# Hybrid attention layer on 8 cores: convolution tapped in PSUM, key loads halved, weight slabs moved between slots

## What was changed

- The convolution no longer copies its inputs to SBUF. `c_gate` is PSUM times the squared `rstd` (into SBUF), the product with `x_in` is written back over its own PSUM bank, the three taps read PSUM, and the gate is scaled in its own PSUM bank. The banks of the late slabs are held until they are tapped, and `CONV_BANKS` is another order. The taps of channel tile 1 are left to `attend`.
- `project` splits one weight slab less (`AHEAD` 10 instead of 11); `attend` splits it first. The last three slabs of `attend`, the output projection's, are split on ScalarE and GpSimd at slots 31, 39, 47 instead of 7, 15, 23. `DIVIDE_SLOTS` are 2, 3, 4 of a head instead of 0, 2, 4.
- `neg_max`, from which the two parts of the shift are taken, lies in PSUM instead of SBUF.
- The keys of a head are loaded in two halves of 1024 positions with a semaphore each, each half as soon as the scores that use its place are done; `q_b` is loaded with the wide keys; the loads of the output projection's raw slabs are spread over the heads.
- The memsets of `q_b`, `q_c` and `shift` go from GpSimd to VectorE.

```diff
@@ -100,9 +100,10 @@
 RAW = 6
 PLACES = 4
 EARLY_CONV = 5
+CONV_BANKS = (3, 4, 5, 3, 2, 4, 6)
 SLAB = C * VC // 2
 
-AHEAD = FIRST_CONV + EARLY_CONV + PLACES - 2
+AHEAD = FIRST_CONV + EARLY_CONV + 1
 ATTEND_AHEAD = FIRST_O + PLACES - 1
 
 
@@ -204,53 +205,69 @@
 class Conv:
 
 
-    def __init__(self, nc, m, k):
-        self.nc, self.k = nc, k
-        self.c_gate = m.sb("c_gate", [P, 2, W])
-        self.x_in = m.sb("x_in", [P, 2, W])
-        self.b_gate = m.sb("b_gate", [P, 2, Q])
-        self.prod = m.sb("prod", [P, W])
+    STEPS = TAPS + 1
+
+    def __init__(self, nc, m, k, psum):
+        self.nc, self.k, self.psum = nc, k, psum
+        self.c_gate = m.sb("c_gate", [P, W])
         self.mixed = m.sb("conv_mixed", [P, Q])
         self.w = m.sb("w_conv", [P, TAPS, KT])
         self.rstd = m.sb("rstd_own", [P, W])
+        self.rstd_sq = m.sb("rstd_own_squared", [P, W])
         self.scaled = m.sem("conv_scaled")
         self.step = m.sem("conv_step")
 
-    STEPS = 2 + TAPS
-
-    def scale(self, dve, n, bank):
+    def bank(self, n):
+
+        return (KV_OUT + KT + n) % RING if n < EARLY_CONV else CONV_BANKS[n - EARLY_CONV]
+
+    def product(self, n):
+        return self.psum[:, self.bank(n), 0:W]
+
+    def scale(self, dve, n):
 
         i, part = n // 3, n % 3
-        if i >= 2:
-            dve.wait_ge(self.step, self.STEPS * (i - 1))
-        to = (self.c_gate, self.x_in, self.b_gate)[part]
-        lo = HALO if part == 2 else 0
-        self.nc.vector.tensor_tensor(to[:, i % 2, :], bank[:, lo:W], self.rstd[:, lo:W], ALU.mult).then_inc(self.scaled, 1)
-
-    def convolve(self, dve, i, steps=range(STEPS)):
+        v, bank = self.nc.vector, self.product(n)
+        if part == 0:
+            if i >= 1:
+                dve.wait_ge(self.scaled, 3 * i - 1)
+            v.tensor_tensor(self.c_gate[:, :], bank, self.rstd_sq[:, :], ALU.mult).then_inc(self.scaled, 1)
+        elif part == 1:
+            dve.wait_ge(self.scaled, 3 * i + 1)
+            v.tensor_tensor(bank, bank, self.c_gate[:, :], ALU.mult).then_inc(self.scaled, 1)
+        else:
+            gate = bank[:, HALO:W]
+            v.tensor_tensor(gate, gate, self.rstd[:, HALO:W], ALU.mult).then_inc(self.scaled, 1)
+
+    def convolve(self, dve, i, back):
         v, done = self.nc.vector, self.STEPS * i
-        for step in steps:
-            back = step - 1
-            if step == 0:
-                dve.wait_ge(self.scaled, 3 * i + 3)
-                if i >= 1:
-                    dve.wait_ge(self.step, done)
-                v.tensor_tensor(self.prod[:, :], self.c_gate[:, i % 2, :], self.x_in[:, i % 2, :],
-                                ALU.mult).then_inc(self.step, 1)
-            elif back < TAPS:
-
-                weight = self.w[:, TAPS - 1 - back, i:i + 1]
-                seen = self.prod[:, HALO - back:HALO - back + Q]
-                dve.wait_ge(self.step, done + step)
-                if back == 0:
-                    v.tensor_scalar(self.mixed[:, :], seen, weight, None, ALU.mult).then_inc(self.step, 1)
-                else:
-                    v.scalar_tensor_tensor(self.mixed[:, :], seen, weight, self.mixed[:, :], ALU.mult,
-                                           ALU.add).then_inc(self.step, 1)
+        dve.wait_ge(self.scaled, 3 * i + (3 if back == TAPS else 2))
+        if done + back > 0:
+            dve.wait_ge(self.step, done + back)
+        if back < TAPS:
+
+            weight = self.w[:, TAPS - 1 - back, i:i + 1]
+            seen = self.product(3 * i + 1)[:, HALO - back:HALO - back + Q]
+            if back == 0:
+                v.tensor_scalar(self.mixed[:, :], seen, weight, None, ALU.mult).then_inc(self.step, 1)
             else:
-                dve.wait_ge(self.step, done + step)
-                v.tensor_tensor(self.k["y"][:, i, :], self.b_gate[:, i % 2, :], self.mixed[:, :],
-                                ALU.mult).then_inc(self.step, 1)
+                v.scalar_tensor_tensor(self.mixed[:, :], seen, weight, self.mixed[:, :], ALU.mult,
+                                       ALU.add).then_inc(self.step, 1)
+        else:
+            v.tensor_tensor(self.k["y"][:, i, :], self.product(3 * i + 2)[:, HALO:W], self.mixed[:, :],
+                            ALU.mult).then_inc(self.step, 1)
+
+    def released(self, pe, n):
+
+        i, part = n // 3, n % 3
+        if part == 0:
+            pe.wait_ge(self.scaled, n + 1)
+        else:
+            pe.wait_ge(self.step, self.STEPS * i + (TAPS if part == 1 else TAPS + 1))
+
+    def last_in(self, bank, end):
+
+        return max(n for n in range(end) if self.bank(n) == bank)
 
 
 
@@ -769,9 +786,12 @@
                     split_value(key)
                 elif key[0] == "conv":
                     dve.wait_ge(projected, n + 1)
-                    conv.scale(dve, key[1], ring_bank(n))
-                    if key[1] % 3 == 2 and key[1] + 1 < EARLY_CONV:
-                        conv.convolve(dve, key[1] // 3)
+                    if key[1] == 0:
+                        dve.wait_ge(rstd_copied, 2)
+                    conv.scale(dve, key[1])
+                    if key[1] % 3 == 2:
+                        for back in range(conv.STEPS):
+                            conv.convolve(dve, key[1] // 3, back)
                 else:
                     scale_key(key)
                 if j + 1 < CHUNKS:
@@ -785,8 +805,10 @@
                 if key == ("k", last, 2):
                     cumulate()
                 if key == ("k", last, KT - 1):
+                    gate_lows()
                     dve.wait_ge(rstd_copied, 1)
-                    gate_lows()
+                    v.tensor_tensor(conv.rstd_sq[:, :], conv.rstd[:, :], conv.rstd[:, :],
+                                    ALU.mult).then_inc(rstd_copied, 1)
                 if key == ("q", 0):
                     dve.wait_ge(own_copied, 1)
                     v.tensor_copy(slabs.own_x()[1], x_lo[:, own_slot, :, own_cols].bitcast(F32))
@@ -823,7 +845,7 @@
     LAST_ALONE = 4
     P_RING, SPLIT_RING = 4, 6
     KEYS = 3
-    DIVIDE_SLOTS = (0, 2, 4)
+    DIVIDE_SLOTS = (2, 3, 4)
     first = FIRST_CONV + EARLY_CONV
     LATE_CONV = CONV_SLABS - EARLY_CONV
     own_slabs = range(AHEAD, ATTEND_AHEAD)
@@ -837,8 +859,8 @@
 
         return min(PIECES * (slot + FIRST_LEAD + 1), len(pieces))
 
-    CONV_BANKS = (2, 3, 4, 5, 2, 4, 6)
-    SLAB_SLOTS = (GROUPS - 1, 2 * GROUPS - 1, 3 * GROUPS - 1)
+    SLAB_SLOTS = (4 * GROUPS - 1, 5 * GROUPS - 1, 6 * GROUPS - 1)
+    RAW_O = {0: (0, 1), 1: (1, 2), 2: (2, 3), 3: (3, 4), 4: (4, 6)}
 
     RSTD_SLOTS, NORM_SLOTS = (23, 31, 39), (48, 50, 52, 55)
 
@@ -869,7 +891,6 @@
         p_lo = m.sb("p_lo", [P, SPLIT_RING, PAIR, Q], F32R)
         run_max = m.sb("run_max", [P, PAIR, Q])
         top = m.sb("top", [P, Q])
-        neg_max = m.sb("neg_max", [P, SPREAD])
         shift = m.sb("shift", [P, SPREAD, ROWS], F32R)
         sums = m.sb("sums", [P, Q])
         num, den, rden = k["num"], k["den"], k["rden"]
@@ -883,7 +904,7 @@
         shift_zeroed = m.sem("shift_zeroed")
         values_set = m.sem("values_set")
         ones_set = m.sem("ones_set")
-        keys_loaded = m.sems("keys_loaded", KEYS)
+        keys_loaded = [m.sems(f"keys_loaded_{half}_", KEYS) for half in ("low", "high")]
         wide_loaded = m.sems("wide_loaded", 2)
         v_loaded = m.sems("v_loaded", 2)
         gain_loaded = m.sem("gain_out_loaded")
@@ -919,14 +940,12 @@
         oT_ps = psum[:, SUM_BANK, 0:Q]
         turn_ps = psum[:, 7, 0:SPREAD * P].rearrange("p (s n) -> p s n", s=SPREAD)
         shift_ps = psum[:, 7, 0:Q]
+        neg_max = psum[:, 7, SPREAD * P:SPREAD * P + SPREAD]
         mix_sum_ps = psum[:, 7, 0:Q]
 
         def score_ps(n):
 
             return psum[:, PAIR * (1 + n % 2):PAIR * (2 + n % 2), 0:Q]
-
-        def conv_ps(n):
-            return psum[:, CONV_BANKS[n], 0:W]
 
         @block.sync
         def _(sp):
@@ -936,31 +955,37 @@
             def stored(src, rows):
                 return src[:, rows, :].rearrange("u r n -> r u n")
 
-            def load_keys(h):
-                s = h % KEYS
-                rows = slice(HD * h, HD * (h + 1))
+            def own_gates(h):
+                return d["gate_rows"][2:4, h:h + 1, SEQ - Q:SEQ].rearrange("r h t -> (r h) t")
+
+            def load_half(h, half):
+
+                s, rows, cols = h % KEYS, slice(HD * h, HD * (h + 1)), slice(SEQ // 2 * half, SEQ // 2 * (half + 1))
                 if h >= KEYS:
-                    sp.wait_ge(scored, GROUPS * (h - KEYS + 1))
-                f_own = d["gate_rows"][2:4, h:h + 1, SEQ - Q:SEQ].rearrange("r h t -> (r h) t")
-                f_key = d["gate_rows"][0:2, h:h + 1, :].rearrange("r h t -> (r h) t")
-                if h < KEYS:
-
-                    sp.dma_start(k_b[SHIFT:ONE_ROW, s, :].bitcast(F32), d["one_rows"]).then_inc(keys_loaded[s], DMA)
```

(105 more changed lines are left out.)

## What the kernel has to compute

```python
def reference(x, g_mix, w_in, b_f, w_conv, g_conv_out, g_attn_out, w_o,
              g_ffn, w_up, w_ffn_conv, w_down, g_final):
    ...
        h = rmsnorm(x, g_mix[l])
        z = h @ w_in[l]                       # 3*512 + 3*512 + 8 columns
        gb, gc, xc = z[..., :o1], z[..., o1:o2], z[..., o2:o3]
        q, k, v, f_logit = ...                # 8 heads of 64
        y_conv = gb * causal_dwconv(gc * xc, w_conv[l])     # 3 taps, 512 channels
        log_f = jax.nn.log_sigmoid((f_logit + b_f[l]).astype(jnp.float32))
        y_attn = fox_attention(q, k, v, log_f)              # q.k/8 + F[t] - F[s], causal softmax
        mix = jnp.concatenate([rmsnorm(y_conv, g_conv_out[l]),
                               rmsnorm(y_attn, g_attn_out[l])], axis=-1)
        x = x + mix @ w_o[l]
        h = rmsnorm(x, g_ffn[l])
        u = causal_dwconv(h @ w_up[l], w_ffn_conv[l])
        a, g = u[..., :D_FF], u[..., D_FF:]
        x = x + (jax.nn.silu(g) * a) @ w_down[l]
    return rmsnorm(x, g_final)
```

## The kernel as it stood

| | us |
|---|---|
| median of 3 runs | 603.08 |
| lowest, highest | 600.86, 605.54 |
| the profiled execution | 599.93 |
| its span, slowest core (cores 592.0 to 598.1) | 598.1 |

### One profiled run, no edit

The page is one execution under the profiler, slowest core; times in us unless marked ns, Lnnn a source line. Parts: engine busy times, 40 slices in busy tenths (PEclk is TensorE's granted clock), DMA queues, the critical chain, the costliest instruction groups (busy, mean ns, idle before and its releaser), DMA issues. The chain is left out here.

```text
span 598.1 us, 10949 instructions; the slowest of 8 cores (592.0 to 598.1 us)
## 1 busy us (share of the span) xinstructions
PE 571.2 (95%) x4254; PEld 544.4 (91%) x4254; DVE 366.9 (61%) x589; ACT 307.2 (51%) x499; POOL 274.6 (46%) x168
## 2 busy tenths in 40 slices
PE   6999999999999988988979999999999999999995
PEld 5799799899998987988979899999999999999995
DVE  2564865565814655778787977587555545554553
ACT  5826044045142623168947688587645455545432
POOL 3941030030007877247535464688655655565401
PEclk9999999999999998999979999999999999999997
DMA  8675442533565797999876990483955544554001
GB/s 230 199 209 180 150 165 109 170 125 128 150 239 157 191 230 175 211 283 210 195 170 147 241 261 2 150 286 113 328 192 207 209 140 180 213 192 160 2 1 71
DMA packets 50443, 104.22 MB, mean 174 GB/s; under 512 B 5404, under 2 KB 25532, under 8 KB 50236
## 3 DMA queue, kind: packets, MB, share of 16 engines
q1 hardware_dynamic: 50104, 103.26, 58.1%
q10 hardware_dynamic: 288, 0.27, 0.1%
HBM read 84.32 MB, written 19.19 MB: 173 GB/s over the span
## 5 line engine op out<-in xcount | busy, mean ns | idle before, releaser
L201 POOL TENSOR_TENSOR w_lo<-w_raw,w_hi 128x1024 fp32r<-128x1024 f32 (+1 forms) x72 | 174.0, 2428 | 131.8 <-ACT w_hi L194 123.7
L194 ACT ACTIVATE w_hi<-w_raw 128x1024 fp32r<-128x1024 f32 (+1 forms) x72 | 75.3, 1057 | 55.2 <-PE psum L86 46.1
L84 PE MATMUL psum<-h_hi,w_hi 128*128 128x258 f32 x352 | 100.1, 284 | 0.0
L86 PE MATMUL psum<-h_hi,w_lo 128*128 128x258 f32 x352 | 99.6, 283 | 0.0
L85 PE MATMUL psum<-h_lo,w_hi 128*128 128x258 f32 x352 | 99.2, 282 | 0.0
L1035 POOL TENSOR_TENSOR p_lo<-p_sb,p_hi 128x516 fp32r<-128x516 f32 x37 | 49.2, 1334 | 55.6 <-ACT p_hi L1176 55.2
L84 PE MATMUL psum<-w_hi,x_hi 128*128 128x260 f32 x256 | 73.1, 286 | 0.0
L86 PE MATMUL psum<-w_hi,x_lo 128*128 128x260 f32 x256 | 72.3, 283 | 0.0
L85 PE MATMUL psum<-w_lo,x_hi 128*128 128x260 f32 x256 | 72.0, 281 | 0.0
L85 PEld LDWEIGHTS psum<-h_lo,w_hi 128*128 128x128 f32 x352 | 66.8, 190 | 0.0
L84 PEld LDWEIGHTS psum<-h_hi,w_hi 128*128 128x128 f32 x352 | 66.6, 189 | 0.0
(11 more groups left out here) (197 smaller groups left out, 1559.9 us busy)
## 6 DMA issues: line engine op xcount, KB each, us to landing
w_raw<-in_w_up SPq DMA_DIRECT2D x44, 512.0 KB, 6.0
dn_raw<-in_w_down SPq DMA_DIRECT2D x22, 512.0 KB, 4.5
v_d<-v_st SPq DMA_DIRECT2D x16, 512.0 KB, 2.8
w_raw<-in_w_own SPq DMA_DIRECT2D x16, 512.0 KB, 7.2
v_h<-v_d SPq DMA_DIRECT2D x8, 1024.0 KB, 8.7
x_raw<-in_x_chunks SPq DMA_DIRECT2D x15, 512.0 KB, 6.8
k_hi_d<-k_hi SPq DMA_DIRECT2D x16, 256.0 KB, 2.3
k_lo_d<-k_lo SPq DMA_DIRECT2D x16, 256.0 KB, 3.3
```

Source lines behind the costliest of these rows:

```text
L84: nc.tensor.matmul(out, l_hi, r_hi, start=start and n == 0, stop=False)
L86: last = nc.tensor.matmul(out, l_lo, r_hi, start=False, stop=stop and n == len(parts) - 1)
L194: self.nc.scalar.activation(hi, raw, ACT.Copy).then_inc(self.hi_ready, 1)
L201: self.nc.gpsimd.tensor_tensor(lo, raw, hi.bitcast(F32), ALU.subtract).then_inc(self.split, 1)
```

## Measured

Run time stayed within half a per cent, up by 0.32%.

| | before | after |
|---|---|---|
| median of 20 runs | 603.18 us | 604.98 us |
| ratio of the runs, 95% interval | | 1.0032 (1.0016 to 1.0047) |
| span of the profiled execution, slowest core | 598.1 us | 603.4 us |
| cores' spans in it | 592.0 to 598.1 us | 589.3 to 603.4 us |

The change makes the kernel 0.3% slower, about 2 us; 595.5 us was forecast, with a range of 590 to 601.5, and 604.98 lies above it.

What follows compares the result with a forecast made beforehand. TensorE was taken to bound the kernel, 571.2 of 598.1 us busy, stopping for VectorE where the change acts. About 11 us removed, less added split costs, gave about 8 us net from 603: 595.5 us, range 590 to 601.5.

Steps and rivals of the forecast that it cites:

- VectorE's operations on SBUF stretch beside a weight split on GpSimd, and those on PSUM don't: Convolution and division on VectorE: beside a split an SBUF product took 2.67 us, not 0.43; PSUM operations kept 0.43.
- The waits for the running maximum and the shift go: First scores on TensorE: about 2.7 us of wait in the first slots and 3 us at the divisions go.
- the shift's 2.2 us: TensorE's wait for the shift, listed at 2.1 us; reading it from PSUM was to give about 1 us.
- The clock's part: Lost clock after those waits: perhaps 1.5 us back in the first slots, 2 us at the divisions on the slowest core.
- The join of the blocks gives 1.3 us: Between the blocks: VectorE ends the first block soon after TensorE, removing about 1.3 of 2.4 us.
- One weight slab is split at the head of the attention block: Head of the second block: one added slab split, for which TensorE may wait about 0.6 us.
- The slab splits at the later slots stretch SBUF operations: Slots 31, 39, 47: low parts, reciprocals and normalisation each stretch by up to 2 us, about 2 to 3 in sum.
- The forecast way to a slower kernel: Slots 31 to 47: three waits of 3 to 4 us, clock falling after each, about 608 us; over 1% slower 0.04.
- The keys' halves and the moved loads remove no wait that the rows show: Loads of the attention heads: halved keys and moved loads were given no gain, and no cost was listed.

## Review

### Why the prediction was wrong

**The main cause.** In this kernel's attention heads the loads became the next bound. TensorE's waits for VectorE fell from 9.0 to 4.4 us a core, and its waits for loads rose from 0.7 to 7.2 us. Two moves of the output projection's weight slabs of 0.5 MB did most of it, on top of heads that ask for their loads sooner. (A slot is one of the 64 steps, of two key tiles each, in which this block works.)

- *The loads of six slabs, earlier asked for in one go behind those of the first heads, were spread over the heads.* From 265 to 350 us the queue then moved 19.4 MB instead of 17.8 MB, and its share went from 90% to 102%, while in the 20 us before (245 to 265 us) the DMA share fell from 1.04 to 0.80. With those six loads alone put back early the changed kernel took 599.85 us, ratio 0.9950 (0.9928 to 0.9973), so the spread loads cost 5 us and turn a gain of 0.5% into a loss of 0.3%.
- *The last of the three slab splits went from slot 23 to slot 47 of 64.* SyncE asks for its loads in program order and stands at a slab load until that split has freed the buffer. The last head's wide keys stand behind this load: they are asked for 5.5 us after the scores that free their place, on every core, instead of 0.0 us. Slots 47 to 63 take 28.7 us instead of 23.9 (waits for loads 3.0 us instead of 0.3, waits for VectorE 0.7 instead of none, a granted clock of 0.94 instead of 0.99). Every run that kept the later splits has it: 5.4 to 5.5 us of delay and 27.6 to 29.0 us for these slots, also where the queue stood nearly idle just before. This is read from the traces; no run moved the split alone.
- *A quicker VectorE lets the heads ask for the same bytes sooner.* With all loads in their old order and only the other changes kept the kernel took 604.53 us, no gain, as the waits for loads rose to 5.6 us a core: 2.9 at the first scores of head 3, which the heads reached some 3 us sooner, and 1.9 behind slot 47. That the pauses of VectorE were what the queue had caught up in is argued from this and not shown: the queue's share was 92% there, hardly more than before.

**Step by step.**

- *VectorE's operations on SBUF stretch beside a weight split on GpSimd, and those on PSUM don't.* Right. The convolution's product went from 2.67 to 0.44 us, the parts of the shift from up to 1.06 to 0.16 us, the division of 86 columns from 4.18 to 0.25 us; the product and the division no longer meet a split, so the test is another operation, one input in PSUM and one in SBUF, which took 0.43 us beside a split. By the Trainium skill, "SBUF — State Buffer", section "Who interferes with whom", a VectorE instruction with two inputs in SBUF contends with a GpSimd one that reads SBUF, and with at most one it doesn't, outside its faster modes. The trace agrees: two SBUF inputs beside a split, 2.67 us; one in PSUM and one in SBUF beside a split, 0.43 us.
- *The waits for the running maximum and the shift go, about 7 us on the slowest core and less on others.* The direction was right, the size a little high. On the mean core they fell by 4.6 us (9.0 to 4.4); the shift's 2.2 us went whole, where 1 us was forecast. The clock's part, some 3.5 us, came early and was lost late: in the 19 us from 226 us on the granted clock rose from a mean of 0.86 to 0.99, worth 2.4 us, and 1.5 us went again behind slot 47. Over the whole span its mean over the cores was 0.985 before and 0.986 after.
- *The join of the blocks gives 1.3 us.* It gave 0.8 (2.1 to 1.3).
- *One weight slab is split at the head of the attention block, TensorE waits 0.6 us.* It waited 0.5 us.
- *The slab splits at the later slots stretch SBUF operations, 2 to 3 us.* Single operations did stretch (a normalisation of 128 x 258 took 1.03 us beside the last split and 0.48 at its shortest, though the kernel before has one of 1.21), but no wait of TensorE longer than 1.5 us for the running maximum or the shift is left. The forecast way to a slower kernel, three long waits for VectorE there, did not come about. What the later slots cost came another way, through the load that waits for the last split; the prediction has no term for it.
- *The keys' halves and the moved loads remove no wait that the rows show.* This is the step that failed. It asked only what the loads remove, and priced what they add at nothing. With the later splits they add 6.5 us of waits a core (0.7 to 7.2). The signs were in the profile: in the heads the DMA share was 0.9 or more in most slices, and a head's values and wide keys have eight or nine slots, some 13 us, to land. A wait of 0.4 to 1.9 us for a load stood already on four cores of the kernel before; the slowest core, whose waits the prediction lists, had none.

The sum on the mean core by measured terms: minus 4.6 (VectorE), minus 0.8 (join), plus 0.5 (slab), plus 6.5 (loads) is plus 1.6 us; the measured ratio is plus 1.9 us. The sum leaves out the clock, so that it comes so near is in part luck.

**Bytes, order and issue.** Bytes: with 0.5 MB less of values loaded a head from head 2 on, all instructions the same, the changed kernel fell to a ratio of 0.9872 (0.9789 to 0.9956), and the kernel before stayed at 0.9996 (0.9942 to 1.0049). Order: with the keys asked for whole and the slabs spread, the time did not move from that of the change (604.95 us); with the slabs early it did, 599.85 us with the keys in halves and 604.53 us with them whole, at nearly the same bytes (18.1 and 17.9 MB). Issue: in the changed kernel with fewer bytes 2.2 of the 2.8 us a core that are left of the waits for loads lie behind slot 47, after a stretch in which the queue was nearly idle. In the kernel before, the slabs' loads and splits moved together gave 604.66 us, ratio 1.0030 (1.0006 to 1.0054), with 4.8 us of waits for loads. The Trainium skill, "DMA: Bandwidth & Descriptors", section "Specifications", gives about 358 GB/s as a core's limit to HBM. Here the queue was full at 18.31 MB in 85 us, 215 GB/s, so a bound read from that limit would have shown room that the measured share did not.

**What stays open.** The change with its slabs early still waits 4.8 us a core for loads, 2.2 of them for the wide keys of the last head. Whether asking for the three slabs behind those keys, or splitting at the earlier slots again, wins the 4 to 5 us that slots 47 to 63 now take more wasn't tried. Nor is it shown why halving the keys helps only when the slabs are early.

### What to carry to other kernels

When a change takes away stalls of the engine that sets the pace, look at what used those stalls: here a DMA queue stood at 90% share beside them, and of 9.0 us of waits for VectorE 4.6 went while 6.5 us of waits for loads came. Price moved loads by the share of the queue in the stretch that they go to, in MB for its length, and not by the waits that they now cause; a slab belongs where the queue has room (here a DMA share of 0.80 from 245 to 265 us, against 1.02 from 265 to 350 us), even if it then lies there unused for 50 us. When a step that frees a buffer moves later, look at which load waits for the buffer, and at what stands behind that load in the same queue: here 5.5 us on every core. And with several cores read the waits of all: the slowest one sets the time, and the new waits ran from 1.7 to 12.7 us.

### What was unexpected

- A full queue moved 215 GB/s with packets mostly of 512 bytes to 2 KB (12,315 of 15,203 under 2 KB), and its share read 102%: a share near 100% is not a measure of bytes. Nor does the share order the times: the changed kernel with its slabs early had 99% and 599.85 us, with all loads as before 92% and 604.53 us.
- A wait for a load late in the block cost the clock too. On the slowest core the granted clock in the 5 us behind a wait of 4.9 us was 0.55, near the lower of the two levels:

```profile
361.00:366.00 5.00, 5.00 (x25) 5.00 (x26) 1.55 (x3) 2.55 (x5) 0.52 (x1) 0.55 0.29 74
```

- The queue's share fell with VectorE as slow as before only where bytes were cut (90% to 77%), without any gain in time: with TensorE waiting for VectorE, room in the queue was worth nothing.
